# A layer kernel in which the GLU product moves from behind the attention to between its pairs of heads

## The chip, the cores and the metric

One core of one Trainium2 chip runs one kernel, launched once. The metric is the device time in microseconds (us) of that core, lower being better. Five engines work side by side, each through a program of its own in order: TensorE (PE), VectorE (DVE), ScalarE (ACT), GpSimd (POOL) and SyncE (SP), which here only issues DMAs. They wait for one another on semaphores only.

## The reference, cut to what matters

One layer: 256 prompt tokens and 8 sample tokens (264 columns, `NT`) share all weights. The first part is an attention over 16 heads in three branches beside a state-space layer (S5); then follow an output projection, a cross-attention and a retrieval of experts.

```python
# attention: 16 query heads of 64, 4 KV heads; compressed, selected and window branch
o = gates[:, :, 0] * o_c + gates[:, :, 1] * o_s + gates[:, :, 2] * o_w
# S5 group: 1024 channels
y = jax.nn.gelu(y)
y = y * jax.nn.sigmoid(y @ w_glu)          # the GLU product, 1024 x 1024
# merge_heads
o = concat([rms_norm(o_a, g_attn_out), rms_norm(o_s, g_ssm_out)]) @ w_out
```

For the samples, keys and values of 256 past positions come from a paged cache (`pool_ks`, `pool_vs`, and `pool_kc`, `pool_vc` for the compressed branch) and from a window buffer (`win_k`, `win_v`).

## The kernel before, in words

All activations lie transposed, channels on partitions, tokens along the row. Everything is fp32. `Z` (in `z_t`) holds the input projection in tiles of 128 channels, its tiles from `U0` on being the input of S5. `Y` holds the attention's output in tiles 0 to 7 and S5's in tiles 8 to 15.

**The ring.** Weights and cache pages pass through four slots of 1 MB (`ring`). The list `segs` fixes which load takes which slot, in order, and `users` what has to be done before the slot may be filled again: gemm tiles (`tile`), or the use of a sample's key pages (`dk_used`) or value pages (`dv_used`). Weights are loaded by SP, pages by POOL.

**The attention.** A unit is one head for one block of 128 queries (32 units), a pair is two units (16 pairs, 0 to 15). Pairs 0 to 7 see 128 keys in each of two branches, pairs 8 to 15 see 256. Of a unit, DVE adds the distance penalty to the scores and so empties their bank (`dve_unit`, L1040), takes the maximum, ACT takes the exponentials (`act_exp`), DVE scales them with one over their sum (L1062), PE transposes (`pe_turn`, L1080), ACT keeps the transposed (`act_keep`, L1088), and PE multiplies by the values (`pe_values`, L1108), after which ACT stores the result (`act_attended`). DVE's program takes the first half of unit u and the second half of unit u-1 interleaved. PE's loop takes for pair p: the scores of pair p+1 (L1023), the values of pair p-1, the two transposes of pair p. The scores of a pair wait until DVE has read the last unit of the pair before.

**Samples in the attention.** After every fourth unit DVE sums a sample's compressed values (`dve_sample_compress`, L832 to L838), eight times in all, at u = 2, 6, ... 30. After pairs 3, 7, 11 and 15 PE scores two samples each (`pe_sample_scores`, L1224).

**Behind the attention.** `pe_sample_turn` transposes the compressed values into four banks (L1234), ACT copies them, then PE does the GLU product in 8 tiles (L1247) while DVE and ACT do the samples' softmax (`dve_sample_weights`, `act_sample_scores`), ACT taking a sigmoid of each tile (L346). Then PE turns the samples' weights (L1254 to L1257), ACT copies them (L1275 to L1279) and `pe_sample_values` multiplies them by the samples' new values (L1343) and the pages (L1350, L1353). Beside these products DVE multiplies `Y` by the gate (L1330) and ACT squares it. Two norms and the product by `w_out` (L326) follow.

Of the kernel before, what the change touches and what calls it, by code (L numbers as in the profile page):

```python
# [16 lines left out]
ALU = mybir.AluOpType  # L17
# [6 lines left out]
P = 128  # L24
D = 2048
KT = D // P
TP, TS = 256, 8
# [104 lines left out]
def build(nc, A):  # L132
    with ExitStack() as ctx:
# [51 lines left out]
        segs = [("z", NZ), ("gate", 1), ("xk", 16), ("xv", 16), ("dk", 8), ("glu", 4), ("dv", 4), ("out", 16),  # L185
# [3 lines left out]
        full, start, at, fill = {}, {}, 0, {}  # L189
        users = []  # L190
        tiles_before, tiles = {}, 0
        for seg, n in segs:
            start[seg] = at
            gemm = seg not in ("dk", "dv", "mk", "mv")
            tiles_before[seg] = tiles
            for j in range(n):
                s = at % 4
                by = ("cache" if seg in nd else "full") + str(s)
                fill[by] = fill.get(by, 0) + 16 * nd.get(seg, 1)
                full[seg, j] = (s, by, fill[by])  # L200
                last = j | 1 if seg == "xv" else (j + 1) * per.get(seg, 1) - 1
                users.append(("tile", tiles + last + 1) if gemm else (seg + "_used", j + 1))
                at += 1
            tiles += n * per.get(seg, 1) if gemm else 0
# [20 lines left out]
        def sp_stream(sp):  # L225
# [4 lines left out]
            def stream(seg, src, cols=D):  # L230
                n = dict(segs)[seg]
                s0 = start[seg]
# [4 lines left out]
                for j in range(min(4, n)):  # L237
                    free(sp, s0 + j)
                    load(j, (s0 + j) % 4)
# [629 lines left out]
        GLU = m_t[:, 0:8 * NT].rearrange("p (t n) -> p t n", n=NT)  # L869

# [135 lines left out]
        SC = [s5s[:, 0:512], s5s[:, 512:1024], s5s[:, 1536:2048], m_t[:, 0:512]]  # L1006
        PT = [m_t[:, 512 + b * 512:1024 + b * 512] for b in range(DEEP_U)]
# [75 lines left out]
        def act_keep(act, u):  # L1083
            nk, b = unit(u)[4], u % DEEP_U
            act.wait_ge(S("att_t"), u + 1)
            if u >= DEEP_U:
                act.wait_ge(S("att_pv"), u - DEEP_U + 1)
            act.activation(PT[b][:, 0:2 * nk], bank[3 + u % 2][:, 0:2 * nk], ACT.Copy).then_inc(S("att_pt"), 1)  # L1088

        def pe_values(pe, pair):  # L1090
# [5 lines left out]
            if pair >= 2:  # L1096
                pe.wait_ge(S("att_o"), pair - 1)
            out = [bank[5 + pair % 2][64 * hh:64 * hh + 64, 0:P] for hh in range(2)]
# [4 lines left out]
            for r in range(2):  # L1103
                for k in range(n):
                    last = r == 1 and k == n - 1
                    for hh in range(2):
                        a = r * 256 + (2 * hp + hh) * HD
                        mm = pe.matmul(out[hh], lhsT=VN[:, k, a:a + HD],  # L1108
                                       rhs=PT[(2 * pair + hh) % DEEP_U][:, (r * n + k) * P:(r * n + k + 1) * P],
# [3 lines left out]

        def act_attended(act, pair):
            qb, hp, g = unit(2 * pair)[:3]
            act.wait_ge(S("att_pv"), 2 * (pair + 1))
            act.activation(Y[:, 4 * hp + g, qb * P:(qb + 1) * P], bank[5 + pair % 2][:, 0:P], ACT.Copy)\
# [4 lines left out]
        SS = x_t[:, 0:2 * (PAST + 1) + 16]  # L1122
        PZ = x_t[:, 544:1568].rearrange("p (m b n) -> p m b n", m=4, b=4)
# [55 lines left out]
        def pool_value_pages(pool):  # L1179
            for b in range(TS):  # L1180
                if b % 2 == 0:
                    free(pool, start["dv"] + b // 2)
# [1286 lines left out]
```

## Time and profile before

| | us |
|---|---|
| median of 3 runs | 2540.35 |
| lowest and highest | 2539.41, 2542.87 |
| profiled execution, its own time | 2541.34 |
| its span | 2539.1 |

| share of the span | |
|---|---|
| PE busy | 82% |
| DVE busy | 49% |
| POOL busy | 37% |
| ACT busy | 13% |

The profile takes the span in stages: the input projection and S5 up to some 500 us, the attention from there to 611, the GLU product and the samples' values to 671, two norms to 687, the output projection, cross-attention and queries to some 1160, and from there on the experts, in which the DMA is busy 97 to 99% of the time. Names are tiles of the program. A tile's name in a row (`sb_m_t`, `sb_ring`) tells the place, the line the operation. PEclk is the share of full speed that TensorE's clock was granted: 1.00 is 2.4 GHz, 0.50 is 1.2 GHz.

### The profile page before, as it was taken

The page shows a single profiled execution, that of the slowest core. Times are in us where ns is not written, and L with a number is a line of the kernel's source. Part 1 is how long each engine was busy: PE and PEld are TensorE (multiplying, and loading weights), DVE is VectorE, ACT ScalarE, POOL GpSimd, SP SyncE. Part 2 cuts the span into 40 slices and gives each one's busy share as a digit, 9 for nine tenths or more (in the row PEclk, how much of TensorE's full clock was granted, in tenths as well). Part 3 has the DMA queues.
Part 4 walks back from the last instruction along what each step waited for, and adds up shares of the span by engine and source line. Part 5 has one row for each costly group of instructions (what it writes and reads, how often), then busy time and mean ns, then how long its engine had stood idle before and what let it go on. Part 6 is the DMA issues. An engine that isn't in the chain of part 4 may idle for free.

```text
span 2539.1 us, 23561 instructions
## 1 busy us (share of the span) xinstructions
PE 2092.6 (82%) x7943; PEld 1290.4 (51%) x7943; DVE 1235.1 (49%) x2259; ACT 324.4 (13%) x806; POOL 951.1 (37%) x1050
## 2 busy tenths in 40 slices
PE   8999999967899997999927777777777777777776
PEld 6887778745587873888712222222222222222222
DVE  5103877575312011126895465554655656555445
ACT  1001111243100010021101001101011110111101
POOL 2003888461100000001484454454544544444453
PEclk9999999979899998999969999999999999999999
DMA  9343333352344469437999999999999999999997
GB/s 356 134 147 147 133 102 131 116 155 93 107 149 151 149 228 378 156 133 317 361 379 424 425 424 424 424 425 424 425 424 424 423 424 424 420 424 422 424 425 289
DMA packets 107292, 758.01 MB, mean 299 GB/s; under 512 B 12952, under 2 KB 12984, under 8 KB 17800
## 3 DMA queue, kind: packets, MB, share of 16 engines
q0 software_dynamic: 82720, 582.35, 55.9%
q1 hardware_dynamic: 24496, 174.71, 18.8%
q8 instruction: 39, 0.64, 0.1%
q14 instruction: 37, 0.30, 0.0%
HBM read 748.72 MB, written 12.48 MB: 300 GB/s over the span
## 4 chain that ended last, share of the span: by engine, by line
PE 46%; DMA 39%; DVE 6%; issue 4%; POOL 3%; ACT 1%; POOLq 0%; SPq 0%; DVEq 0%; ACTq 0%
DMA sb_m_t<-in_peer_v,sb_z_t 25%; PE bank L337 16%; PE bank L2130 8%; PE bank L326 6%; DMA sb_ring<-in_peer_v,sb_z_t 5%; DMA sb_mk_t<-in_peer_u,sb_z_t 5%; PE bank L688 4%; PE bank L681 4%; POOL sb_ring L1979 1%; DMA sb_ring<-in_peer_u,sb_z_t 1%; PE bank L1247 1%; DMA sb_ring<-in_mem_v 1%; DMA sb_mk_t<-in_peer_v,sb_z_t 1%; POOL sb_m_t L1979 1%; PE bank L1350 1%
## 5 line engine op out<-in xcount | busy, mean ns | idle before, releaser
L2130 PE MATMUL bank<-sb_ring,sb_con 128*128 128x512 f32 x976 | 460.3, 616 | 193.7 <-DMA sb_ring<-in_peer_v,sb_z_t 192.4
L2130 PEld LDWEIGHTS bank<-sb_ring,sb_con 128*128 128x128 f32 x976 | 179.9, 194 | 472.6 <-issue 262.5
L2094 DVE SCALAR_TENSOR_TENSOR sb_ring<-sb_ring,sb_y_t 128x2048 f32<-128x2048 f32 x108 | 246.9, 2291 | 182.2 <-DMA sb_ring<-in_peer_u,sb_z_t 180.2
L2130 PE MATMUL bank<-sb_mk_t,sb_con 128*128 128x512 f32 x488 | 227.0, 608 | 76.9 <-DMA sb_mk_t<-in_peer_v,sb_z_t 76.9
L2130 PE MATMUL bank<-sb_m_t,sb_con 128*128 128x512 f32 x488 | 227.0, 608 | 69.4 <-DMA sb_m_t<-in_peer_v,sb_z_t 69.4
L2116 ACT ACTIVATE sb_con<-sb_con,sb_h_t 128x128 f32<-128x128 f32 x240 | 95.1, 401 | 1062.7 <-PE bank L2130 989.7
L1979 POOL DMA_INDIRECT sb_ring<-in_peer_v,sb_z_t x132 | 146.6, 1110 | 221.4 <-PE bank L2130 190.6
L337 PE MATMUL bank<-sb_x_t,sb_ring 128*128 128x264 f32 x1024 | 228.2, 386 | 0.0
L337 PEld LDWEIGHTS bank<-sb_x_t,sb_ring 128*128 128x128 f32 x1024 | 194.6, 190 | 33.3
L2130 PEld LDWEIGHTS bank<-sb_mk_t,sb_con 128*128 128x128 f32 x488 | 88.3, 191 | 215.5 <-issue 104.6
L2130 PEld LDWEIGHTS bank<-sb_m_t,sb_con 128*128 128x128 f32 x488 | 88.4, 191 | 208.0 <-issue 103.1
L2094 DVE SCALAR_TENSOR_TENSOR sb_mk_t<-sb_mk_t,sb_y_t 128x2048 f32<-128x2048 f32 x54 | 123.8, 2292 | 142.4 <-DMA sb_mk_t<-in_peer_u,sb_z_t 142.4
L2094 DVE SCALAR_TENSOR_TENSOR sb_m_t<-sb_m_t,sb_y_t 128x2048 f32<-128x2048 f32 x54 | 123.9, 2295 | 137.6 <-DMA sb_m_t<-in_peer_u,sb_z_t 137.6
L1979 POOL DMA_INDIRECT sb_ring<-in_peer_u,sb_z_t x120 | 155.5, 1296 | 76.7 <-POOL sb_z_t L1999 36.8
L337 PE MATMUL bank<-sb_y_t,sb_ring 128*128 128x264 f32 x768 | 171.2, 386 | 0.0
L337 PEld LDWEIGHTS bank<-sb_y_t,sb_ring 128*128 128x128 f32 x768 | 145.9, 190 | 25.0
L1985 POOL COPY sb_z_t<-sb_z_t 128x8 int32<-128x8 int32 x5 | 2.2, 445 | 361.9 <-DVE sb_z_t L1888 356.9
L1979 POOL DMA_INDIRECT sb_mk_t<-in_peer_v,sb_z_t x66 | 70.6, 1070 | 152.4 <-PE bank L2130 142.4
L1979 POOL DMA_INDIRECT sb_m_t<-in_peer_v,sb_z_t x66 | 73.9, 1120 | 141.8 <-PE bank L2130 130.7
L681 PE MATMUL bank<-sb_m_t,sb_ring 128*128 128x256 f32 x512 | 116.4, 387 | 3.9 <-DMA sb_ring<-in_w_xk 3.9
L389 DVE TENSOR_TENSOR sb_h_t<-sb_h_t,bank 128x264 f32 x32 | 13.7, 429 | 215.4 <-PE bank L337 136.1
L688 PE MATMUL bank<-sb_ring,sb_m_t 128*128 128x256 f32 x512 | 118.3, 391 | 0.0
(446 smaller groups left out, 2744.5 us busy)
## 6 DMA issues: line engine op xcount, KB each, us to landing
sb_ring<-in_w_z SPq DMA_DIRECT2D x28, 1024.0 KB, 5.0
sb_ring<-in_w_xk SPq DMA_DIRECT2D x16, 1024.0 KB, 5.0
sb_ring<-in_w_xv SPq DMA_DIRECT2D x16, 1024.0 KB, 5.3
sb_ring<-in_w_out SPq DMA_DIRECT2D x16, 1024.0 KB, 4.9
sb_ring<-in_w_xq SPq DMA_DIRECT2D x16, 1024.0 KB, 4.9
sb_ring<-in_mem_k SPq DMA_DIRECT2D x16, 1024.0 KB, 7.2
sb_ring<-in_mem_v SPq DMA_DIRECT2D x16, 1024.0 KB, 8.6
sb_ring<-in_w_xo SPq DMA_DIRECT2D x16, 1024.0 KB, 5.0
```

Of the source, the lines that this page charges most:

```text
L326: mm = pe.matmul(bank[k % 4][:, 0:src.shape[2]], lhsT=R[:, s, t, :], rhs=src[:, t, :], start=(t == 0), stop=(t == kts - 1))
L337: mm = pe.matmul(bank[k][:, 0:src.shape[2]], lhsT=R[:, s, t, :], rhs=src[:, t, :], start=(t == 0), stop=(t == kts - 1))
L389: dve.tensor_tensor(at_, at_, bank[k][:, 0:NT], ALU.add).then_inc(S("evac"), 1)
L681: mm = pe.matmul(mem_bank(n), lhsT=R[:, s, t, :], rhs=M[:, t, :], start=(t == 0), stop=(t == KT - 1))
L688: mm = pe.matmul(mem_bank(n), lhsT=M[:, t, b * P:(b + 1) * P], rhs=R[:, s:s + 2, t, :], start=(t == 0), stop=(t == KT - 1))
L1247: mm = pe.matmul(bank[n % 4][:, 0:NT], lhsT=R[:, s, n % 2 * 8 + t, :], rhs=Y[:, 8 + t, :], start=(t == 0), stop=(t == 7))
L1350: pe.matmul(bank[5][rows, 0:256], lhsT=PZ[:, m, b // 2, c:c + 32], rhs=ring[:, s * D + b % 2 * 1024 + m * 256:s * D + b % 2 * 1024 + (m + ...
L1979: pool.indirect_dma_start(SLOT[slot], None, A[table], bass.IndirectOffsetOnAxis(IXS[half][:, k:k + 1], 0))\
L1985: pool.tensor_copy(IXS[half], EIX[0][:, g:g + NSLOT]).then_inc(S("ixs"), 1)
L2094: dve.scalar_tensor_tensor(out=SLOT[k], in0=SLOT[k], scalar=1.0, in1=XN[blk], op0=ALU.mult, op1=ALU.mult, accum_out=ACTV[:, bass.ds(i * 4 ...
L2116: act.activation(DIAG[j], ident, ACT.Copy, scale=WGT[blk][:, bass.ds(i * 4 + (j + col - blk * SLOTS), 1)])\
L2130: mm = pe.matmul(bank[b0 + q][:, :], lhsT=DIAG[j], rhs=SLOT[k][:, q * 512:(q + 1) * 512], start=start, stop=stop)
```

## The change

The eight tiles of the GLU product go between the pairs: tile n behind the transposes of pair `GLU_AT[n]`, into bank 6, which the values no longer use (they all go to bank 5). ACT only copies each tile; one sigmoid over all 2112 columns stands behind the attention. The samples are scored behind pairs 2, 6, 9 and 12, their compressed values are summed after other units (`COMPRESSED_AT`), transposed one bank at a time from pair 13 on, and the samples' softmax is done by DVE after units 27 and 30 and by ACT at unit 28. Its buffers move to the rows of `z_t` that only S5 read, and to `x_t` and `m_t`; the transposed probabilities have three buffers instead of four. In the ring the GLU weights and the key pages alternate.

```diff
-        segs = [("z", NZ), ("gate", 1), ("xk", 16), ("xv", 16), ("dk", 8), ("glu", 4), ("dv", 4), ("out", 16),
+        segs = [("z", NZ), ("gate", 1), ("xk", 16), ("xv", 16), ("glu", 4), ("dk", 8), ("dv", 4), ("out", 16),
...
+            if seg == "glu":
+                tiles_before["dk"] = tiles
+                order = [x for j in range(n) for x in (("glu", j), ("dk", 2 * j), ("dk", 2 * j + 1))]
...
-        SC = [s5s[:, 0:512], s5s[:, 512:1024], s5s[:, 1536:2048], m_t[:, 0:512]]
-        PT = [m_t[:, 512 + b * 512:1024 + b * 512] for b in range(DEEP_U)]
+        SC = [s5s[:, 0:512], s5s[:, 512:1024], s5s[:, 1536:2048], x_t[:, 4112:4624]]
+        PT = [m_t[:, 2112 + b * 512:2624 + b * 512] for b in range(3)]
...
         def act_keep(act, u):
-            if u >= DEEP_U:
-                act.wait_ge(S("att_pv"), u - DEEP_U + 1)
+            if u >= 3:
+                act.wait_ge(S("att_pv"), u - 2)
...
+        GLU_AT = (0, 1, 3, 4, 7, 8, 10, 11)
+        SCORED_AT = (2, 6, 9, 12)
+        COMPRESSED_AT = (3, 5, 11, 13, 17, 19, 23, 25)
+        TURNED_AT = (13, 14, 15, 16)
+
+        def pe_glu(pe, n):
+            if n == 0:
+                pe.wait_ge(S("y_gelu"), 1)
+                pe.wait_ge(S("c_d"), 6)
+            pe.wait_ge(S("evac"), tiles_before["glu"] + n)
+            s = arrived(pe, "glu", n // 2)
+            for t in range(8):
+                mm = pe.matmul(bank[6][:, 0:NT], lhsT=R[:, s, n % 2 * 8 + t, :], rhs=Y[:, 8 + t, :],
+                               start=(t == 0), stop=(t == 7))
+            mm.then_inc(S("tile"), 1)
+
+        def act_glu(act, n):
+            act.wait_ge(S("tile"), tiles_before["glu"] + n + 1)
+            act.activation(GLU[:, n, :], bank[6][:, 0:NT], ACT.Copy).then_inc(S("evac"), 1)
...
+        def pe_sample_turn(pe, n):
+            if n == 0:
+                pe.wait_ge(S("evac"), tiles_before["glu"] + 8)
+                pe.wait_ge(S("cmp_s"), COMPRESSED_V * TS)
+            else:
+                pe.wait_ge(S("dec_act"), n)
...
         def act_sample_scores(act):
+            act.wait_ge(S("dec_pe"), 5)
             act.wait_ge(S("dec_dve"), 12)
+            act.wait_ge(S("att_pv"), UNITS)
...
+            act.activation(GLU_RAW, GLU_RAW, ACT.Sigmoid).then_inc(S("glu_s"), 1)
             act.wait_ge(S("o_ssm"), 1)
...
             for pair in range(UNITS // 2 + 1):
                 if pair + 1 < UNITS // 2:
                     pe_scores(pe, pair + 1)
+                if pair in TURNED_AT:
+                    pe_sample_turn(pe, TURNED_AT.index(pair))
                 if pair:
                     pe_values(pe, pair - 1)
                 if pair < UNITS // 2:
                     pe_turn(pe, 2 * pair)
                     pe_turn(pe, 2 * pair + 1)
-                    if pair % 4 == 3:
-                        pe_sample_scores(pe, pair // 4)
-            pe_sample_turn(pe)
+                    if pair in GLU_AT:
+                        pe_glu(pe, GLU_AT.index(pair))
+                    if pair in SCORED_AT:
+                        pe_sample_scores(pe, SCORED_AT.index(pair))
+                else:
+                    pe_sample_weights(pe)
...
-                if u >= 4 and u % 2 == 0:
-                    act_attended(act, (u - 4) // 2)
+                if u >= 3 and u % 2:
+                    act_attended(act, (u - 3) // 2)
+                if u % 2 == 0 and u // 2 - 1 in GLU_AT:
+                    act_glu(act, GLU_AT.index(u // 2 - 1))
+                if u % 2 == 0 and u // 2 - 1 in TURNED_AT:
+                    act_sample_turn(act, TURNED_AT.index(u // 2 - 1))
+                if u == 28:
+                    act_sample_exp(act)
...
                 dve_unit(dve, u)
-                if u % 4 == 2:
-                    dve_sample_compress(dve, u // 4)
-            dve_sample_weights(dve)
+                if u in COMPRESSED_AT:
+                    dve_sample_compress(dve, COMPRESSED_AT.index(u))
+                if u == 27:
+                    dve_sample_scores(dve)
+                if u == 30:
+                    dve_sample_weights(dve)
+            dve_sample_out(dve)
```

Lines of the changed program are 5 to 27 higher than those before. On PE around pair 7, before (L1080 are the transposes, L1224 the sample scores, L1023 the scores of pair 9's units one pair ahead, L1101 and L1108 the values):

```order
L1080 MATMUL bank<-sb_con,sb_s5s 128x128 [waits s_att_pt,s_att_w]
L1080 MATMUL bank<-sb_con,sb_s5s 128x128
L1080 MATMUL bank<-sb_con,sb_m_t 128x128 [waits s_att_pt,s_att_w]
L1080 MATMUL bank<-sb_con,sb_m_t 128x128
L1224 MATMUL bank<-sb_ring,sb_x_t 32x512 [waits s_cmp_s,s_cache3,s_cache2]
...
L1023 MATMUL bank<-sb_z_t 128x256 [waits s_att_m]
L1023 MATMUL bank<-sb_z_t 128x256 x3
L1101 MATMUL bank<-sb_x_t 64x128 [waits s_att_o,s_att_pt]
```

And at the same place now (L1086 transposes, L1132 the GLU tile, L1029 the scores, L1107 and L1114 the values):

```order
L1086 MATMUL bank<-sb_con,sb_s5s 128x128 [waits s_att_pt,s_att_w]
L1086 MATMUL bank<-sb_con,sb_s5s 128x128
L1086 MATMUL bank<-sb_con,sb_x_t 128x128 [waits s_att_pt,s_att_w]
L1086 MATMUL bank<-sb_con,sb_x_t 128x128
L1132 MATMUL bank<-sb_y_t,sb_ring 128x264 [waits s_full2,s_evac]
L1132 MATMUL bank<-sb_y_t,sb_ring 128x264 x7
L1029 MATMUL bank<-sb_z_t 128x256 [waits s_att_m]
L1029 MATMUL bank<-sb_z_t 128x256 x3
L1107 MATMUL bank<-sb_x_t 64x128 [waits s_att_o,s_att_pt]
```

A GLU tile stands where the sample scores stood, between a pair's transposes and the next scores. On PE behind the last pair's values, before (L1234 turns compressed values, L1247 is the GLU product, L1254 turns the samples' weights):

```order
L1108 MATMUL bank<-sb_m_t,sb_c_st 64x128 x8
L1234 MATMUL bank<-sb_con,sb_x_t 15x128 [waits s_att_o]
L1234 MATMUL bank<-sb_con,sb_x_t 15x128 x15
L1247 MATMUL bank<-sb_y_t,sb_ring 128x264 [waits s_y_gelu,s_evac,s_att_pt,s_full0,s_dec_dve,s_dec_act]
...
L1254 MATMUL bank<-sb_con,sb_x_t 128x128 [waits s_dec_dve,s_evac]
L1254 MATMUL bank<-sb_con,sb_x_t 128x128 x3
```

And now (L1264 is the fourth bank of compressed values, L1278 to L1281 the weights, L1370 the new values):

```order
L1264 MATMUL bank<-sb_con,sb_x_t 15x128 [waits s_dec_act]
L1264 MATMUL bank<-sb_con,sb_x_t 15x128 x3
L1107 MATMUL bank<-sb_x_t 64x128 [waits s_att_o,s_att_pt]
L1107 MATMUL bank<-sb_x_t 64x128
L1114 MATMUL bank<-sb_m_t,sb_c_st 64x128 x8
L1278 MATMUL bank<-sb_con,sb_z_t 128x128 [waits s_dec_dve,s_att_pt]
L1278 MATMUL bank<-sb_con,sb_z_t 128x128 x3
L1279 MATMUL bank<-sb_con,sb_z_t 15x128
L1281 MATMUL bank<-sb_con,sb_x_t 8x128 x2
L1370 MATMUL bank<-sb_x_t 128x256 [waits s_dec_act]
```

Nothing stands between the last values and the samples' weights any more. On ACT at unit 16 now (L1075 the exponentials, L1094 the transposed probabilities, L1138 the copy of a GLU tile, L1143 the stored result); before, the third row was not there:

```order
L1075 ACTIVATE sb_s5s,sb_small<-sb_s5s,sb_small 128x256
L1094 ACTIVATE sb_m_t<-bank 128x256 [waits s_att_pv,s_att_t]
L1138 ACTIVATE sb_m_t<-bank 128x264 [waits s_tile]
L1075 ACTIVATE sb_s5s,sb_small<-sb_s5s,sb_small 128x256 [waits s_att_m]
L1075 ACTIVATE sb_s5s,sb_small<-sb_s5s,sb_small 128x256
L1094 ACTIVATE sb_m_t<-bank 128x512 [waits s_att_pv,s_att_t]
L1143 ACTIVATE sb_y_t<-bank 128x128 [waits s_att_pv]
```

The exponentials of unit 17 stand behind the copy of the GLU tile.

## Rows read from the trace of the kernel before

**Rows 1.** The page: span, busy time, and DMA share in 40 slices.
```profile
span 2539.1 us, 23561 instructions
...
DMA  9343333352344469437999999999999999999997
```

**Rows 2.** Chain of waits, 484 to 692 us: start, us, what.
```profile
614.79 28.76 PE bank L1247 x128
...
646.30 1.12 PE bank L1343 x4
...
650.77 3.55 PE bank L1350 x8
...
661.81 1.84 PE bank L1350 x8
```

**Rows 3.** Timeline, a compress among units: start, us, what, [idle before <-releaser].
```profile
566.59 0.68 DVE L1040 SCALAR_TENSOR_TENSOR sb_s5s<-sb_con,bank 128x512 f32<-128x512 f32 x1
...
568.86 1.41 DVE L832 TENSOR_TENSOR sb_b_st<-sb_ring,sb_wcmp 128x256 f32<-128x256 f32 x4
...
571.66 0.68 DVE L1040 SCALAR_TENSOR_TENSOR sb_m_t<-sb_con,bank 128x512 f32<-128x512 f32 x1
...
572.40 2.08 PE L1023 MATMUL bank<-sb_z_t 64*128 64x256 f32 x8 [2.75 <-DVE sb_m_t L1040]
```

**Rows 4.** Timeline, DVE in the first, fifth, seventh and last of the units.
```profile
504.99 0.42 DVE L1040 SCALAR_TENSOR_TENSOR sb_s5s<-sb_con,bank 128x256 f32<-128x256 f32 x1 [3.97 <-PE bank L1023]
...
511.30 0.42 DVE L1040 SCALAR_TENSOR_TENSOR sb_s5s<-sb_con,bank 128x256 f32<-128x256 f32 x1
...
515.70 0.41 DVE L1040 SCALAR_TENSOR_TENSOR sb_s5s<-sb_con,bank 128x256 f32<-128x256 f32 x1
...
603.24 0.73 DVE L1062 TENSOR_SCALAR sb_m_t<-sb_m_t,sb_small,sb_gn 128x256 f32<-128x256 f32 x2
```

**Rows 5.** Windows, one of 4 us; the columns stand in its first row.
```profile
core 0: us, PE busy (x) PEld busy (x) DVE busy (x) ACT busy (x) POOL busy (x), PEclk, DMA share, GB/s
...
652.00:656.00 4.00, 4.00 (x10) 1.23 (x9) 0.00 (x0) 0.00 (x0) 0.00 (x0) 0.50 0.14 43
```

**Rows 6.** Timeline, PE and ACT in a pair with 256 keys, full clock.
```profile
592.53 1.13 PE L1023 MATMUL bank<-sb_z_t 64*128 64x256 f32 x8
...
594.34 1.04 PE L1108 MATMUL bank<-sb_m_t,sb_c_st 128*64 128x128 f32 x16
...
595.32 0.66 PE L1080 MATMUL bank<-sb_con,sb_s5s 128*128 128x128 f32 x4
```

**Rows 7.** Chain of waits, the second sample scores.
```profile
577.90 2.80 PE bank L1224 x22
```

**Rows 8.** Timeline, the samples' softmax and its neighbours.
```profile
610.50 0.69 DVE L1294 TENSOR_TENSOR sb_x_t<-bank,sb_con 128x512 f32<-128x512 f32 x1 [6.53 <-PE bank L1108]
...
615.12 0.27 DVE L1314 MEMSET sb_x_t<- 15x256 f32 x1
...
616.05 0.17 DVE L1316 TENSOR_SCALAR sb_small<-sb_small 128x3 f32<-128x3 f32 x1 [0.65 <-ACT sb_x_t L1267]
...
617.43 0.36 DVE L1326 TENSOR_SCALAR sb_x_t<-sb_con,sb_x_t 128x8 f32<-128x8 f32 x2
```

**Rows 9.** Timeline, ACT's pieces.
```profile
612.72 2.02 ACT L1264 ACTIVATE sb_b_st<-bank 15x512 f32<-15x512 f32 x4 [2.01 <-PE bank L1234]
...
618.74 1.28 ACT L346 ACT_TABLE_LOAD   x1 [2.72 <-PE bank L1247]
...
646.49 2.24 ACT L273 ACTIVATE sb_m_t<-sb_y_t 128x528 f32<-128x528 f32 x4 [0.24 <-DVE sb_y_t L1330]
```

**Rows 10.** POOL's timeline: page loads before and beside a compress.
```profile
539.49 0.94 POOL L1176 DMA_INDIRECT sb_ring<-in_pool_vc,sb_idx_i  x1 [0.30 <-issue]
540.74 2.15 POOL L1176 DMA_INDIRECT sb_ring<-in_pool_ks,sb_idx_i  x1 [0.30 <-issue]
```

More of the change, by code:

```diff
@@ L188, in build @@
         per = {"glu": 2}
-        full, start, at, fill = {}, {}, 0, {}
+        full, pos, at, fill = {}, {}, 0, {}
         users = []
@@ L192, in build @@
         for seg, n in segs:
-            start[seg] = at
             gemm = seg not in ("dk", "dv", "mk", "mv")
             tiles_before[seg] = tiles
-            for j in range(n):
-                s = at % 4
[L198 to L202, printed above, removed]
+            tiles += n * per.get(seg, 1) if gemm else 0
+            order = [(seg, j) for j in range(n)]
+            if seg == "glu":
+                tiles_before["dk"] = tiles
+                order = [x for j in range(n) for x in (("glu", j), ("dk", 2 * j), ("dk", 2 * j + 1))]
+            elif seg == "dk":
+                order = []
+            for name, j in order:
+                s = at % 4
+                by = ("cache" if name in nd else "full") + str(s)
+                fill[by] = fill.get(by, 0) + 16 * nd.get(name, 1)
+                full[name, j], pos[name, j] = (s, by, fill[by]), at
+                last = j | 1 if name == "xv" else (j + 1) * per.get(name, 1) - 1
+                by_tile = name not in ("dk", "dv", "mk", "mv")
+                users.append(("tile", tiles_before[name] + last + 1) if by_tile else (name + "_used", j + 1))
                 at += 1
-            tiles += n * per.get(seg, 1) if gemm else 0
             if seg == "gate":
@@ L237, in stream @@
                 for j in range(min(4, n)):
-                    free(sp, s0 + j)
-                    load(j, (s0 + j) % 4)
+                    free(sp, pos[seg, j])
+                    load(j, pos[seg, j] % 4)
                     if seg == "z" and j == 0:
@@ L1095, in pe_values @@
                 pe.wait_ge(S("c_pt"), 2)
-            if pair >= 2:
-                pe.wait_ge(S("att_o"), pair - 1)
-            out = [bank[5 + pair % 2][64 * hh:64 * hh + 64, 0:P] for hh in range(2)]
+            if pair:
+                pe.wait_ge(S("att_o"), pair)
+            out = [bank[5][64 * hh:64 * hh + 64, 0:P] for hh in range(2)]
             n = nk // P
@@ L1116, in act_attended @@
             act.wait_ge(S("att_pv"), 2 * (pair + 1))
-            act.activation(Y[:, 4 * hp + g, qb * P:(qb + 1) * P], bank[5 + pair % 2][:, 0:P], ACT.Copy)\
+            act.activation(Y[:, 4 * hp + g, qb * P:(qb + 1) * P], bank[5][:, 0:P], ACT.Copy)\
                 .then_inc(S("att_o"), 1)
-        SS = x_t[:, 0:2 * (PAST + 1) + 16]
-        PZ = x_t[:, 544:1568].rearrange("p (m b n) -> p m b n", m=4, b=4)
-        PZC = x_t[0:NC, 1568:1824].rearrange("p (b n) -> p b n", b=4)
+        SS = z_t[:, U0 * NT:U0 * NT + 2 * (PAST + 1) + 16]
+        PZ_RAW, PZC_RAW = z_t[:, 6368:7392], m_t[0:NC, 3648:3904]
+        PZ = PZ_RAW.rearrange("p (m b n) -> p m b n", m=4, b=4)
+        PZC = PZC_RAW.rearrange("p (b n) -> p b n", b=4)
         PTN = x_t[0:TS, 1824:2080]
@@ L1327, in dve_sample_weights, with dve_sample_out @@
             assert do.n == 19
-            dve.wait_ge(S("evac"), tiles_before["out"])
+        def dve_sample_out(dve):
+            dve.wait_ge(S("glu_s"), 1)
             dve.tensor_tensor(Y[:, 8:16, :], Y[:, 8:16, :], GLU, ALU.mult).then_inc(S("o_ssm"), 1)
```

85 lines of the change are left out of this document (36 added, 49 removed).

## The prediction

> **What bounds the kernel now.** I began with the page [rows 1]: from some 1160 us the DMA is busy 97 to 99% of the time with the experts' rows. That stage is not touched, and it starts when the work before it ends, so microseconds won at 500 to 690 us should come out at the end one for one. Next the chain of waits over that stretch [rows 2]: the GLU product stands on it as one block of 28.76 us, all PE, between the attention and the samples' values. The last scaling of the attention ends at 603.24 + 0.73 = 603.97 [rows 4], and the samples' product begins with the new values at 646.30 [rows 2]: 42.3 us.
>
> In the attention itself PE, DVE and ACT take turns. It lasts from 504.99 to 603.97 [rows 4], 99.0 us for 30 units. The timeline shows what a compress costs [rows 3]: DVE goes from the head of unit 22 to that of unit 23 in 571.66 - 566.59 = 5.07 us, of which the compress is 571.66 - 568.86 = 2.80, and PE sits idle for 2.75 us until DVE has read the next bank. So eight times DVE works on a sample's values while PE has nothing. A GLU tile is 28.76 / 8 = 3.6 us of PE at 2.4 GHz. That is the cover that the change looks for: 3.6 us of PE beside 2.8 us of DVE.
>
> **The tail.** Removed: the turning of 16 blocks, four ACT copies, the GLU product, and the sample scores of the last pair. What is left from the last scaling to the new values: transposes 0.66 [rows 6], ACT's keep about 0.6, one of four copies of a turned bank (2.02 / 4 = 0.5 [rows 9]) and 0.5 of turning ahead of the last values, values 1.5 (0.44 + 1.04, the latter in [rows 6]), the samples' weights turned 1.0, copied 1.2, and the semaphores between, which I take from the gaps of 0.1 to 0.3: 6.8 us. The tail falls by 42.3 - 6.8 = 35.5 us. The late sigmoid costs nothing: a table load of 1.28, a sigmoid of 2112 columns that I put at 2.2 like the four squares over as many columns, DVE's product at 2.4, then those squares at 2.24 [rows 9]: 8.1 us beside samples' values of some 24. What is late next is those values.
>
> **The attention, pair by pair.** Take the head of DVE's odd unit as zero. PE turns the second unit (0.66), does the tile (3.6) and then the scores that DVE's next even unit needs (1.13 with 256 keys [rows 6], 0.7 with 128); with 0.3 for semaphores they are there at 5.7 or 5.0. DVE needs 2.2 or 1.6 for its unit and 2.8 for the compress, 5.0 or 4.4. So PE is last, by 0.6. The first of two neighbouring pairs costs that. Behind it PE's values and transposes come late, ACT keeps them late, and the exponentials stand behind ACT's copy of the tile, which costs DVE about 1.1 us in the second pair; there DVE with its compress is last and hides the tile. Both come to the same length, 8.1 us a pair with 256 keys and 6.8 with 128. Where one stands alone it is bare: tile 3 (behind pair 3, with no compress) and the compress behind unit 13. A bare pair with 128 keys is 515.70 - 511.30 = 4.4 us [rows 4]. Sample scores take 2.8 to 3.0 at full clock [rows 7] in a place where DVE has a unit to do.
>
> Sum at full clock from the head of unit 2: three pairs with tile and compress 3 x 6.8; pair 3 with the tile alone 6.7; pairs 2 and 6 with sample scores 6.0 and 6.4; the pair with a bare compress 6.0; four pairs with 256 keys, tile and compress 4 x 8.1; pair 9 with sample scores 7.1. That is 85.0 up to unit 26. Then the softmax of the samples. DVE's part was in the shadow of the GLU product and now stands in its queue ahead of unit 28: 615.39 - 610.50 = 4.9 us [rows 8]; everything of unit 28 and after is behind it, and PE waits for those. It starts when the last sample scores are done, 3.8 us after the head of unit 27: 2.2 + 3.8 + 4.9 = 10.9. ACT's three exponentials and a copy push unit 29 by 0.8: 6.3. The weights, 617.79 - 616.05 = 1.75 [rows 8], stand between units 30 and 31: 7.9 to the end. In all 110.1, against 99.0: the attention grows by 11.1 us.
>
> **The clock.** At full clock the change gives 35.5 - 11.1 = 24.4 us. But the scores of [rows 3] took 2.08 us, right behind PE's idle 2.75, where others took 1.13 [rows 6]: half clock after idleness. Seven of the eight compresses leave no such gap now, so I expect fewer drops; the first pairs, the bare compress and the units from 27 on, where PE waits for DVE's softmax, keep them. Where PE is last each costs its work once more. I charge 5 us, between 0 and the 35 of the second rival.
>
> The samples' values are themselves split: 3.55 us for eight matmuls before 659 us, 1.84 after [rows 2], and at 652 to 656 PE is busy all 4.00 us at a granted 0.50 [rows 5]. I keep what the trace has, 24 us, and add 0.5 because the turn now comes in cold. The bounds: 8 groups with their companion at 2.4 us each is 19, at 4.5 each 36, so from 5 less to 12 more.
>
> The Trainium skill, "TensorE: Matmul & The Clock Gate", in the part on the clock gate, says that PE is slow by default and that sustained activity releases it. By that rule those values would run at 2.4 GHz almost throughout and the stage be 5 us shorter. The row of 652 to 656 us contradicts it: busy throughout, and still at half. The sum goes by the row.
>
> **Loads.** The ring order moves the second sample's pages behind the last memory tile: POOL can issue them from about 503.2, its seven issues take 8.3, and they land some 3 us later, near 515; DVE wants them near 515.4. The others have 2 to 5 us to spare. I charge nothing.
>
> **Sum.** -35.5 + 11.1 + 5 + 0.5 = -18.9. The profiled execution took 2541.34, 1.0 more than the median, so it gives 2522.4, and the median of the runs 2521.5. I say 2521.5.
>
> **Rivals.** First, *PE at full clock*: with the gaps filled the clock stays up through the attention, perhaps through the values: 24 to 30 us less, 2511 to 2516. For it: the gaps of [rows 3] are what the tiles fill. Against it: the softmax at unit 27 opens a gap of its own, and the row at 652 us. Chance 0.15.
>
> Second, the one that ends on the other side, *tiles at half clock*. If most tiles run at 1.2 GHz, each takes 7.2 us, and with its scores at 2.08 PE is last by 5 us and more instead of 0.6: 4.4 a tile, 35 over eight, and 5 more in the sample scores. That gives 35.5 - 11.1 - 40 = -16, so 2556. It decides from six of eight tiles on: six lose 26 us, more than the 24 won. For it: the clock was halved in much of the attention. Against it: what went before each drop was PE waiting for a compress, which now has a tile beside it. Chance 0.06, and 0.03 for a draw.
>
> Third, *page loads come late*. POOL's page loads take 0.94 us each but 2.15 where one falls beside a compress [rows 10]. The Trainium skill, "SBUF — State Buffer", says in its warning on DMAs from GpSimd that some DVE operations lock GpSimd out of a shared port while it writes descriptors. The row agrees as to the length. With five late samples at 2 to 3 us each: 10 to 12 less won, 2532. Against it: only one or two of seven issues were stretched. Chance 0.16, together with any mixture of it and half-clock tiles that leaves a gain under 12 us.
>
> That the change doesn't do what it says is hard to see: the order puts each tile where it claims, and nothing remains between the last values and the samples' weights.
>
> **How the numbers follow.** The forecast has 0.60, from 2514 to 2529. The rival below has 0.15, late loads 0.16, the draw 0.03 and slower 0.06. Leaving out half of the fast rival and all from 2533 on gives 2512 to 2533. Faster by more than 0.2% (5 us, what the measurement can tell from none) is 0.60 + 0.15 + 0.16 = 0.91; 0.03 and 0.06 for the others.
>
> **What would show it.** In the profile after: (1) from the last scaling of unit 31 to the first matmul on the new values under 8 us; (2) the stretch from unit 2 to there 107 to 119 us; (3) the tiles at 3.6 us, at most two or three at 7, and PE's waits on DVE's heads much shorter; (4) DVE idle under 1 us ahead of each compress, or the loads were late; (5) the samples' values 19 to 29 us, ending with the same 15 us of norms; (6) all later stages as long as before. If (1) holds and the gain is under 12 us, the attention has eaten it and (2) will say so.

## The result

The kernel before took 2540.35 us (median of 3, 2539.41 to 2542.87), the changed one 2513.48 us (median of 3, 2510.33 to 2515.27). The ratio is 0.9886, with an interval of 0.9872 to 0.9899: 29 us less by the ratio, 27 by the medians. The forecast was 18.9 us less. The gain was real and larger than forecast; the first rival's case (24 to 30 us, "2511 to 2516") came true.

In the profiled execution of the changed kernel the span fell from 2539.1 us [rows 1] to

```profile
span 2511.6 us, 23547 instructions
...
DMA  9344333253344487438999999999999999999996
```

The stage of the experts' rows is as saturated as before (DMA row) and only starts earlier. DVE at the start and end of the attention, in the timeline, answers to [rows 4] (the start is the head of unit 2, the third unit, in both kernels; the prediction counts from there too); behind it stands the chain of waits of the changed kernel, which answers to [rows 2]:

```profile
504.93 0.42 DVE L1046 SCALAR_TENSOR_TENSOR sb_s5s<-sb_con,bank 128x256 f32<-128x256 f32 x1 [3.81 <-PE bank L1029]
...
612.74 0.74 DVE L1068 TENSOR_SCALAR sb_x_t<-sb_x_t,sb_small,sb_gn 128x256 f32<-128x256 f32 x2
```

```profile
618.69 0.58 PE bank L1278 x4
...
620.81 1.12 PE bank L1370 x4
621.93 1.84 PE bank L1377 x8
...
638.65 1.84 PE bank L1377 x8
640.49 0.55 PE bank L1380 x2
641.04 3.77 PE bank L288 x16
...
656.55 3.58 PE bank L331 x15
```

The GLU's block of 28.76 us is off the chain. The attention runs from 504.93 to 612.74 + 0.74 = 613.48, which is 108.6 us (before 99.0). The new values start at 620.81, 7.3 us later (before 42.3). All eight groups of the samples' values take 1.84 us, none 3.55 as at 650.77 in [rows 2]; the stage takes 641.04 - 621.93 = 19.1 us, where before it took 671.36 - 647.42 = 23.9. The norms behind it take 15.5 us in both, and the out product starts at 656.55 instead of 686.88. So +9.6 - 35.0 - 4.8 = -30.2, which the difference of 30.3 confirms.

Behind that point both kernels do the same work. These are windows over the same stages of the changed kernel (out, xq, cross attention, memory values, xo, queries); columns: length, PE busy, granted clock, DMA share, GB/s:

```profile
656.55:776.17 119.62, 114.87 (x515) 0.99 0.42 144
776.17:893.54 117.37, 116.79 (x512) 0.98 0.41 141
893.54:948.51 54.97, 51.20 (x436) 1.00 0.86 332
948.51:983.53 35.02, 21.26 (x100) 0.65 1.01 423
983.53:1102.04 118.51, 116.24 (x515) 0.99 0.43 151
1102.04:1109.16 7.12, 7.12 (x49) 0.76 0.15 64
```

and of the kernel before:

```profile
686.88:809.52 122.64, 117.89 (x515) 0.97 0.41 140
809.52:925.70 116.18, 115.60 (x512) 0.99 0.41 143
925.70:980.38 54.68, 51.06 (x436) 1.00 0.86 334
980.38:1014.25 33.87, 21.40 (x101) 0.65 1.01 423
1014.25:1131.38 117.13, 114.87 (x514) 1.00 0.45 157
1131.38:1136.84 5.46, 5.46 (x49) 1.00 0.22 92
```

A stage is shorter or longer by 0.3 to 3 us, and in four of the six by as much as the granted clock differs: out 3.0 shorter at 0.99 against 0.97, the last 1.7 longer at 0.76 against 1.00. The lead is 30.3 at 656, 33.3 at 776 and 27.7 at 1109, and the end is 27.5 earlier. The work of these stages is the same in both kernels; where their half-clock moments fall is not. Executions of one program differ too: the ratios below compare medians, while the windows, chains and timelines are each of one execution.

### The profile page after: what moved, and what is told of

It is laid out like the page before. It is cut to its first block, busy times and chain, and to the rows that moved or that the text cites. A ratio compares the mean times of both kernels' runs of the same rounds, so it can differ in the third digit from the quotient of the medians.

```text
span 2511.6 us, 23547 instructions
## 1 busy us (share of the span) xinstructions
PE 2073.6 (83%) x7943; PEld 1279.9 (51%) x7943; DVE 1235.5 (49%) x2259; ACT 324.2 (13%) x806; POOL 950.4 (38%) x1050
## 4 chain that ended last, share of the span: by engine, by line
PE 46%; DMA 42%; DVE 5%; issue 4%; POOL 2%; ACT 1%; POOLq 0%; SPq 0%; DVEq 0%; ACTq 0%
DMA sb_m_t<-in_peer_v,sb_z_t 20%; PE bank L342 16%; DMA sb_mk_t<-in_peer_v,sb_z_t 15%; PE bank L2173 8%; PE bank L331 5%; PE bank L693 4%; PE bank L686 4%; DMA sb_mk_t<-in_peer_u,sb_z_t 3%; DMA sb_ring<-in_w_z 1%; DMA sb_ring<-in_mem_v 1%; POOL sb_ring L2022 1%; PE bank L1132 1%; POOL sb_m_t L2022 1%; DMA sb_ring<-in_mem_k 1%; DMA sb_ring<-in_peer_v,sb_z_t 1%
## 5 line engine op out<-in xcount | busy, mean ns | idle before, releaser
L342 PEld LDWEIGHTS bank<-sb_x_t,sb_ring 128*128 128x128 f32 x1024 | 194.6, 190 | 33.3
```

What stands on the lines that cost most here:

```text
L342: mm = pe.matmul(bank[k][:, 0:src.shape[2]], lhsT=R[:, s, t, :], rhs=src[:, t, :], start=(t == 0), stop=(t == kts - 1))
```

## The experiments

Two theories. **Clock and cover**: an idle PE lowers its own clock, so a tile beside a compress hides it and also keeps PE at 2.4 GHz. **Plain work**: PE bounds the attention anyway, and the clock comes as it likes. All comparisons below are with the kernel before; the changed kernel has 0.9886 there. I call "up to the out product" the time from the head of unit 2 to the first matmul of out, from the profile: 181.9 us before, 151.6 after. Its granted clock is read in three windows, here of the kernel before:

```profile
505.00:540.00 35.00, 23.75 (x170) 0.71 0.67 215
540.00:575.00 35.00, 22.78 (x164) 0.78 0.30 87
575.00:600.00 25.00, 19.22 (x178) 0.89 0.23 85
```

The clock has two levels, 2.4 and 1.2 GHz (1 and 0.5), so the time at half clock is 2 x (1 - clock) x length: 20.3 + 15.4 + 5.5 = 41 us of 95. The changed kernel has 3.5:

```profile
505.00:540.00 35.00, 29.62 (x220) 1.00 0.78 275
540.00:575.00 35.00, 28.35 (x218) 0.95 0.36 113
575.00:600.00 25.00, 21.12 (x168) 1.00 0.53 150
```

**1. Dummy tiles in the kernel before.**

```
+                    if pair % 2 == 0:
+                        pe_filler(pe, 8, 6)      # 8 matmuls, identity x 128x264, into bank 6
```

> The kernel before with eight dummy tiles of the GLU tile's size (8 matmuls of 128x264 with the identity, results unread) behind pairs 0, 2, ... 14 of the attention, and all pairs' values in one bank so that the dummies have one; the GLU itself stays where it was. It adds 8 x 3.6 = 28.8 us to PE and takes nothing away. Theory (PE has 22 us of idle time there, behind VectorE's compressed sums, and idle time also costs clock): the stretch from unit 2 to the last scaling grows from 99.0 us by 0 to 10 us, a third of the 28.8 or less, and its granted clock rises. Rival (PE bounds the attention anyway, the tiles' place makes no difference): it grows by 20 to 29 us, 2560 to 2569 us in all.

Ratio 0.9973 (0.9961 to 0.9984): with 28.8 us of useless work added to PE, the kernel was **7 us faster**. The attention went from 99.0 to 94.6 us. The same windows of this run:

```profile
505.00:540.00 35.00, 28.69 (x229) 1.00 0.66 218
540.00:575.00 35.00, 30.41 (x236) 1.00 0.29 84
575.00:600.00 25.00, 22.33 (x188) 1.00 0.22 85
```

No half clock at all, and this is no accident of one execution: over the whole span the mean granted clock was 0.970 to 0.977 in this run's ten executions, and 0.960 to 0.966 in the 25 of the kernel before beside them. In its timeline the filler ends in the next scores without a gap, and the scores take 1.14, not 2.08 behind an idle 2.75 [rows 3]:

```profile
567.07 3.73 PE L1536 MATMUL bank<-sb_h_t,sb_con 128*128 128x264 f32 x16
570.72 1.14 PE L1023 MATMUL bank<-sb_z_t 64*128 64x256 f32 x8
```

Plain work is out (it said +20 to 29), and even my expectation of 0 to +10 was too cautious: the sign is that of a gain.

**2. Its control**, one bank for all pairs' values and no dummies.

```
-            out = [bank[5 + pair % 2][64 * hh:64 * hh + 64, 0:P] for hh in range(2)]
+            out = [bank[5][64 * hh:64 * hh + 64, 0:P] for hh in range(2)]
```

> The kernel before with all pairs' values in one bank and no dummy tiles: the control of the run with dummies. Theory: each pair's values wait for the copy of the pair before, which was done long before, so 0 to +2 us. Rival: the copy is late at each pair, about +0.5 us x 15 = +7 us, and the dummies' run must be read against this one.

Ratio 1.0009 (1.0000 to 1.0019), attention 100.5. The bank costs 1.5 us there at most, the clock stays low (0.959 to 0.964 in ten executions), and the dummies' gain is their own.

**3. Fillers in the pause ahead of the samples' values**, kernel before.

```
+            pe_filler(pe, 1, 7)                  # behind the GLU product
...
+            pe_filler(pe, 3, 7)                  # ahead of the new-values matmul
```

> The kernel before with four filler matmuls (identity by 128x264, results unread): one behind the GLU's product waits and three ahead of the new-values matmul, where PE pauses before the samples' values. Theory (the pause is what lowers the granted clock in the first 10 us of the samples' values): that stretch runs at full clock, 23.9 us become about 19, and the kernel gains 3 to 5 us. Rival (the samples' small matmuls draw the lower clock themselves, or the moment is drawn): the stretch stays at 23 to 24 us, and the kernel is between the same and 1.5 us slower for the fillers.

The windows over these values, first of this run, then of the kernel before:

```profile
645.00:665.00 20.00, 20.00 (x85) 1.00 0.62 204
```

```profile
645.00:659.00 14.00, 12.80 (x34) 0.63 0.45 138
659.00:671.00 12.00, 12.00 (x52) 1.00 0.55 188
```

The stage took 19.1 us instead of 23.9, and the time up to the out product fell by 3.9. The gain in the whole, 0.9991 (0.9982 to 1.0001), is 2 us and not resolved. So the same small matmuls can run at full clock from the first on; that it was the fillers which brought this rests on one profiled execution, and on run 4, which goes the other way.

**4. One more wait ahead of the same values**, in the changed kernel.

```
             pe.wait_ge(S("dec_act"), 9)
+            pe.wait_ge(S("glu_s"), 1)
```

> The changed kernel with one more wait of PE ahead of the samples' values, for ScalarE's sigmoid of the GLU, which keeps PE idle for 2 to 4 us there. Theory (the pause ahead of the samples' values lowers the clock in them): their first 10 us run at half clock, so the stretch goes from 19.1 to about 24 us and the kernel loses the 2 to 4 us and about 5 more, 6 to 9 us. Rival (the clock there doesn't follow from the pause): only the 2 to 4 us are lost.

The wait grew to 4.56 us, and behind it the clock fell:

```profile
624.26 2.04 PE L1371 MATMUL bank<-sb_x_t 8*128 8x256 f32 x4 [4.56 <-ACT sb_m_t L1301]
626.23 3.33 PE L1378 MATMUL bank<-sb_ring,sb_z_t 128*32 128x256 f32 x8
629.50 0.61 PE L1381 MATMUL bank<-sb_b_st,sb_m_t 15*32 15x256 f32 x2
```

The group at 626.23 takes 3.33 instead of 1.91 in the timeline (1.84 in the chain) and the new values 2.04 instead of 1.12. Direction right, size not: half clock until 629.5 only, 5.3 us lost up to the out product. Over all it lost 10 us (0.9926, 0.9909 to 0.9942), of which 1.9 stood already ahead of unit 2 and the rest lies in later stages.

**5. No compressed sums in the attention**, in the kernel before and in the changed one; the samples' compressed scores are of zeros.

```
-            dve_compress(do, ..., CKS[:, :, SAMPLES[n], :], 2)
+            do(dve.memset(CKS[:, :, SAMPLES[n], :], 0.0))
```

> The kernel before without VectorE's compressed sums of the samples in the attention (one clearing of the same tile in their place, so the samples' compressed scores are of zeros). Theory: PE's idle time there, 22 us, goes, and with it the half-clock stretches behind it: the attention falls from 99 to 72 to 78 us. Rival (the half clock comes whatever PE waits for): only 15 to 18 us go, to 81 to 84 us, and the share of half clock stays.

> The changed kernel without VectorE's compressed sums of the samples in the attention (one clearing in their place). Theory (the tiles cover most of them): the attention falls from 108.6 us by 8 to 12 us (the bare one behind unit 13, 2.8 us, the second half of the pairs with tiles, where VectorE comes last, and one half-clock stretch), against 20 us or more in the kernel before. Rival (they still bound the attention): 15 us or more fall.

Before: attention 99.0 to 69.9, so 29.1 us less, over the 21 to 27 expected (ratio 0.9878, 0.9861 to 0.9894). Changed: 108.6 to 103.1, only 5.5 less (ratio 0.9872, 0.9856 to 0.9888), under the expected 8 to 12. The pair of runs prices the move. Without the sums, tiles and softmax cost 103.1 - 69.9 = 33.2 us, more than the 28.8 of the tiles alone; with them, 9.6. The difference of 23.6 us is what PE's idling behind DVE had cost and what the tiles took back, its clock included. Over all it is the same: without the sums the two kernels cannot be told apart (0.9878 and 0.9872), so nearly the whole gain of the change hangs on the idling.

**6. Tiles of half size**; each leaves out half of its sum.

```
-            for t in range(8):
+            for t in range(4):
```

> The changed kernel with GLU tiles of 4 matmuls instead of 8 (each leaves out half of its sum): 8 x 1.8 = 14.4 us less for PE at full clock. Theory (half of the tiles stand beside VectorE's compressed sums, where PE was not last by more than 0.6 us): 7 to 10 us less than the changed kernel. Rival 1 (PE bounds every pair): 13 to 15 us less. Rival 2 (with shorter tiles PE waits again and loses clock): under 5 us less.

Nothing won: ratio 0.9891 (0.9875 to 0.9908), attention 109.0 against 108.6, though PE has 14.4 us less to do. The windows:

```profile
505.00:540.00 35.00, 25.25 (x188) 0.90 0.79 275
540.00:575.00 35.00, 28.62 (x197) 0.81 0.36 109
575.00:600.00 25.00, 20.15 (x168) 0.93 0.52 147
```

Half clock is back to 7.0 + 13.3 + 3.5 = 24 us. The timeline shows one such place: PE waits, and the sample scores that take 1.48 us at full clock take 2.78.

```profile
520.17 0.69 PE L1086 MATMUL bank<-sb_con,sb_s5s 128*128 128x128 f32 x2 [2.86 <-DVE sb_s5s L1068]
520.79 2.78 PE L1251 MATMUL bank<-sb_ring,sb_x_t 128*32 128x512 f32 x8
```

The second of the two rivals named there was right. All four executions of this run had a mean granted clock of 0.966 to 0.968, the seven of the changed kernel (here and in run 9) 0.970 to 0.974, so this too is more than one execution's course.

**7. The samples' softmax behind the attention again**, tiles left inside.

```
-                if u == 27:
-                    dve_sample_scores(dve)
-                if u == 30:
-                    dve_sample_weights(dve)
+            dve_sample_scores(dve)
+            dve_sample_weights(dve)
```

> The changed kernel with the samples' softmax (VectorE's 4.9 us at unit 27, ScalarE's exps, VectorE's weights at unit 30) done behind the attention instead of inside; tiles and the thirteenth pair's scoring stay. Theory by terms: the attention gets shorter by about 5 us (the gap at unit 27) and the tail from the last scaling to the new-values matmul longer by 8 to 10 us, so +3 to +6 us, and the samples' values fall to half clock behind the pause, another +3 to +5: +6 to +11 us in all. Rival (only the GLU tiles' move is worth anything): within 2 us of the changed kernel.

Attention 105.4 (3.1 less), tail 10.3 (2.9 more), values 21.1 (2.0 more; a pause of 3.55 us stands some us ahead of them), first part +2.8 in all; ratio 0.9894 (0.9878 to 0.9911), not told apart from the changed kernel. The first GLU tile, 90 us ahead of anything that this edit touches, ran at half clock in this execution:

```profile
507.25 5.42 PE L1132 MATMUL bank<-sb_y_t,sb_ring 128*128 128x264 f32 x16
```

In the changed kernel it took 3.74, and the pair is 1.7 us shorter there. Without that, by subtraction, the attention would be 4.8 less (the 5 expected) and the first part 4.5 longer. My +6 to +11 was still too much: the tail grew by 2.9 instead of 8 to 10, because DVE's chain begins while PE and ACT still turn, copy and multiply for the last pair, so it isn't bare. The softmax's move inside brings 3 to 5 us by this profile and none that the ratios resolve; the GLU's move brings the rest.

**8. Tile 3 behind pair 5; two clearings at unit 15; both.**

```
-        GLU_AT = (0, 1, 3, 4, 7, 8, 10, 11)
+        GLU_AT = (0, 1, 4, 5, 7, 8, 10, 11)
...
+                if u == 15:
+                    dve_sample_clear(dve)        # the two memsets, taken out of dve_sample_scores
```

> The changed kernel with the GLU tile of pair 3 behind pair 5 instead, where a compressed sum stands bare (PE idle 2.8 us, then a half-clock stretch of 3.4 us). Theory: the tile goes into the gap, so pair 3 falls by 3.6 us less what its exp waits show, and pair 6 grows by about 0.8; the half-clock stretch behind the gap goes (1.7 us): 3 to 5 us less. Rival (the tile is only moved, PE has as much to do): within 1 us.

> The changed kernel with VectorE's two clearings of the samples' weights (0.6 us each) at unit 15, where VectorE is idle for 4.4 us, instead of at the head of the softmax at unit 27, which keeps the next head of VectorE late. Theory: unit 27's gap shrinks by their 1.2 us: 1.0 to 1.5 us less, and more if the half-clock stretch behind the gap goes. Rival: the gap's end is set by ScalarE's copy or by PE, and nothing changes.

> The changed kernel with both edits, the tile of pair 3 behind pair 5 and the two clearings at unit 15. Theory: the gains add, 4 to 6 us less than the changed kernel. Rival (one gap less only moves where the half clock falls): the gain in the attention is given back behind it, within 2 us.

Ratios 0.9905 (0.9891 to 0.9918), 0.9891 (0.9873 to 0.9908) and 0.9901 (0.9888 to 0.9915). Up to the out product the profiles give 150.8, 149.0 and 150.3 against 151.6. With the clearings alone, attention and tail are 4.0 us shorter and the samples' values, begun at half clock, 1.6 longer; none of it shows over all. With the tile moved, the stretch at 546 us ran at full clock as the theory has it, but the first tile, which stands 19 us ahead of the edit, at half (5.43 us from 507.31 on). Here the granted clock differs from the changed kernel's already at 240 to 280 us (0.96 and 0.95 against 1.00), where no edit reaches. The other run with the tile moved has both marks too (5.42 us from 507.00 on). By subtraction the move itself brings about 2 us in the attention, under the 3 to 5 expected.

**9. The changed kernel again, and with its two long waits filled.** Seven filler matmuls stand between the two turns of pairs 6 and 13; those of pair 13 write over the compressed values that were just turned into the same bank for the first two samples.

```
                     pe_turn(pe, 2 * pair)
+                    if pair in (6, 13):
+                        pe_filler(pe, 7, {6: 4, 13: 8}[pair])
                     pe_turn(pe, 2 * pair + 1)
```

> The changed kernel itself once more, as the partner of the two runs beside it. Its first measurement was 0.9886 of the kernel before; another execution should agree within 0.002, that is 5 us, and its profile shows how much of the clock's course is drawn anew in each execution.

> The changed kernel with seven filler matmuls (identity by 128x264, results unread; 7 x 0.45 = 3.2 us at full clock) in each of the two places where TensorE still waits over 3 us for VectorE: between the two turns of pair 6 (behind the bare compressed sum) and of pair 13 (behind the samples' softmax). They fill waits of 3.8 and 3.7 us and take nothing away. Theory (idle time of PE is what lowers the clock behind it): the half-clock stretches at 546 and 601 to 607 us go, so the attention gets 3 to 6 us shorter although PE does more, and the kernel takes 2506 to 2511 us by the same comparison. Rival (the clock falls somewhere else instead, or is drawn): within 1.5 us of the changed kernel.

> The changed kernel with the same two groups of fillers and VectorE's two clearings at unit 15. Theory: the gains of both add, 5 to 8 us less than the changed kernel, about 2503 to 2508 us; the filler of pair 13 then lies in a wait that is 1.2 us shorter, so up to 0.8 us of it may show. Rival: the fillers only move the half-clock stretches to a later stage, and only the 1 to 2 us of the clearings stay.

The repetition: 0.9881 (0.9864 to 0.9897), and its profile has the half-clock moments where the first had them (from 546, 601 and 611 us on), 151.5 up to the out product. These two executions agree, but that is no rule. The four of this run took 2508.69 to 2514.76 us at a mean granted clock of 0.974 to 0.970, and the five with the clearings alone (run 8) 2506.93 to 2517.27 at 0.973 to 0.969. A part of the clock's course is drawn with each execution, as the half-clock stretches of runs 7 and 8 ahead of their edits also suggest. With fillers, in the three windows:

```profile
505.00:540.00 35.00, 29.55 (x220) 1.00 0.79 275
540.00:575.00 35.00, 31.38 (x245) 1.00 0.40 121
575.00:600.00 25.00, 22.77 (x175) 1.00 0.53 152
```

Full clock, attention 106.2 instead of 108.6, tail 6.0 instead of 7.3, 148.0 up to the out product: 3.5 less with 6 us more work. But the ratio is 0.9888 (0.9872 to 0.9905), and with the clearings as well 0.9891 (0.9873 to 0.9910); there the attention was 105.2 us and the samples' values fell back to 22.3. The local part of the theory holds, the promised 2506 us does not. The profiled execution with fillers was also the fastest of its four, 2510.16 us; the other three took 2513.10 to 2514.43. Run 8's profile of the clearings is the fastest of its five likewise. What these profiles save is the gain of a good execution as much as of the edit.

**10. Real tiles where the dummies stood.**

```
+        GLU_AT = (0, 2, 4, 6, 8, 10, 12, 14)
+        SCORED_AT = (3, 7, 11, 15)
+        COMPRESSED_AT = (2, 6, 10, 14, 18, 22, 26, 30)
+        TURNED_AT = ()                           # the samples' turns behind the last values
```

> The changed kernel with its GLU tiles behind pairs 0, 2, ... 14, VectorE's compressed sums and the sample scores where the kernel before has them (behind units 2, 6, ... 30 and pairs 3, 7, 11, 15), so that a tile stands beside every compressed sum and never beside two in a row, and the samples' turns and softmax behind the attention. The run with dummies in these places had an attention of 94.6 us without a half-clock stretch; the changed kernel has 108.6. Theory (where each cover stands decides what it hides, and a full cover keeps the clock up): attention 95 to 98 us, tail from the last scaling to the new-values matmul 15 to 19 us instead of 7.3 (the samples' turns, softmax and weights are bare there), so 0 to 5 us less than the changed kernel up to the samples' values, and less still if these keep the full clock. Rival (the attention with real tiles, ScalarE's copies of them and three instead of four buffers of kept weights costs as much anywhere): attention 104 us or more, 5 us or more slower than the changed kernel.

> The same with VectorE's two clearings of the samples' weights at unit 16 instead of ahead of the softmax: 1.2 us off the tail, in which VectorE's chain is bare, and 1.2 us in a unit of the attention without a compressed sum, where VectorE may be last. Theory: between 1.2 us less and none. Rival: no difference.

Slower than the changed kernel: 0.9918 (0.9904 to 0.9932) and 0.9915 (0.9901 to 0.9929). The attention took 106.0 and 103.9 us instead of 95 to 98, about what the rival named there has (104 or more), but not for its reason. Here are the pages that the prediction's third rival feared, in the timeline of DVE:

```profile
535.92 1.43 DVE L837 TENSOR_TENSOR sb_b_st<-sb_ring,sb_wcmp 128x256 f32<-128x256 f32 x4 [5.93 <-DMA sb_ring<-in_win_k]
...
565.33 1.44 DVE L837 TENSOR_TENSOR sb_b_st<-sb_ring,sb_wcmp 128x256 f32<-128x256 f32 x4 [2.97 <-DMA sb_ring<-in_win_k]
```

All waits of this kind sum to 9.6 us, and to 9.3 in the second run; without them 96.4 would be left, as the dummies promised. That is a subtraction, not a run. The ring hands out its slots in the order GLU, page, page; with the tiles spread out, a slot of weights is given back one to three pairs later. The turns and the softmax, now bare, make the tail 16.1 us, and from within its pause of 3.98 us the granted clock is 0.51, from 622 to 643 us. (This profile is of the slowest of five executions, 2530.01 us; the others took 2519.81 to 2525.00.) The version that was to beat both beat only the kernel before.

## Why the prediction was right and wrong

**The tail, right.** Forecast 42.3 to 6.8, measured 7.3: -35.0 for -35.5. The late sigmoid was hidden as worked out (1.28 + 1.96, DVE's product 2.36, squares 2.24, all beside PE's values).

**The pairs at full clock, right in form and 4 us too long.** The first pairs came out at 6.7 and 6.6 us (forecast 6.8), pairs 5 and 6 at 6.9 and 6.1 (6.8 and 6.0), the four heavy ones at 7.3, 7.6, 8.1 and 7.8 (8.1), the one with the softmax at 10.6 (10.9), the next at 5.4 (6.3) and the last at 8.7 (7.9). The pair of 4.4 us [rows 4] that served as the bare one was partly at half clock; in run 1 the same pair takes 3.6. The sum said 110.1; with nearly no half clock (run 9) the attention is 106.2. So about +7 instead of +11.

**The clock in the attention, charged at twice its size.** I charged 5 us on top. The changed kernel against run 9 shows 2.4 (108.6 against 106.2), though run 9 has 6 us more work in its waits. Together these two terms are 16.1 forecast and 9.6 measured: 6.5 of the 11.4 us between forecast (18.9 less) and measurement (30.3 less) up to the out product. The cause was named rightly (drops follow idleness, seven of eight gaps go). The 41 us of half clock in the kernel before are not a term that was forgotten: the 110.1 is a length at full clock, set against the measured 99.0, and holds their going already. Run 1 shows that going and the cover together, 28.8 us more work in 4.4 us less time; it does not divide the two.

**The samples' values, the step whose mechanism failed.** "The sum goes by the row": a PE that was busy all 4.00 us at a granted 0.50 [rows 5] was read as a property of this stream, and 24.5 us were kept. They took 19.1: 5.3 of the 11.4 us (the tail gave 0.5 back). The stream is not slow by itself: in run 3 the same matmuls, entered from a busy PE, ran at 1.00 throughout, and [rows 2] had them at 1.84 us already at 661.81. The row was right about its moment and said nothing about the stage; it lay inside a slow stretch that had begun before it. A part of the 4.8 us is luck: behind the same pause of 1.20 us this stage took 19.1 us in the repetition and with fillers, but 20.7 in run 6 and with the clearings alone, and 22.3 with both (run 9). None of these came to 24.5.

The Trainium skill, "TensorE: Matmul & The Clock Gate", in its part on the clock gate, has activity as what releases a clock that is low by default; by that rule I had worked out 5 us less for this stage and set it aside. Measured were 4.8, and the sum would have been right to go by the rule. The trace agrees as to that size. It doesn't account for run 10, where PE was busy with this stream for all 14.79 us from 627.81 to 642.60, at a granted 0.50.

**Loads, right with little to spare.** DVE waited 0.36 us for pages at 534.54, nowhere else in the changed kernel. Run 10 shows how near that was.

**The later stages, wrong in detail.** They were not "as long as before": the windows above are up to 3.0 us shorter and up to 1.7 longer, 2.7 us in sum against the change.

**The signs.** (1) to (5) all came out inside their bounds (tail 7.3, attention 108.6, tiles 3.6, wait for pages 0.36, values 19.1), and the forecast was still 8 to 10 us too high. They were too wide to tell it from its first rival.

**The rivals.** The first took place, with its mechanism, and got 0.15; [rows 3] spoke for it, and the softmax gap that was held against it exists (PE idle 3.67 us at 601.67, then half clock) and cost little. Tiles at half clock did not happen in this execution (in runs 7 and 8 one of eight did); on the tiles' line stand min, median and max in ns of all their 128 matmuls:

```profile
L1132 PE MATMUL bank<-sb_y_t,sb_ring x128: 386/386/401, 507.3 to 587.1; 128*128 128x264 f32 x128
```

Late loads did not happen in this kernel either.

**What stays open.** A pause of 1.20 us stands ahead of the new values in both kernels; before, half clock followed, and after it did not, and among the variants with the same pause it followed in some (run 6, the clearings) and not in others. Longer pauses there (3.55, 3.98 and 4.56 us) were followed by half clock each time. What besides the last pause decides, what ends a slow stretch while PE is busy, and how much is drawn with the execution was not separated. Nor was it shown where runs 8 and 9 lost the 1 to 4 us that they had won by 656 us: their intervals of 0.13 to 0.19% don't resolve them, and executions of one program lie up to 10 us and more apart.

## What to carry over

Work moved into an engine's idle time is priced twice: by what it adds, and by the clock that the idleness had cost. When a stage is at half clock, look at what PE did before the stage, not at the stage, before carrying its duration over to a kernel in which that has changed. Test a placement first with dummy work in the kernel before: eight filler tiles said in one run that there was room for 28.8 us. And look at how far the executions of one program lie apart before you read a few us from one profile.

## What the runs showed of the hardware

Adding 28.8 us of useless matmuls made the kernel 7 us faster (0.9973), and taking 14.4 us of matmuls out of the changed one made it no faster (109.0 against 108.6 us of attention, half clock up from 3.5 to 24 us of 95). The mean granted clocks say the same over many executions: 0.970 to 0.977 with the dummies against 0.960 to 0.966, and 0.966 to 0.968 with half tiles against 0.970 to 0.974. The half-clock moments fell at the same places in two executions of one program, but executions of one program also differed by up to 10 us with the mean granted clock (2506.93 us at 0.973, 2517.27 at 0.969), and three runs (7, and two of 8) had a tile at half clock 19 to 90 us ahead of their edits. Stages that were not edited, up to 480 us behind those that were, came out 3.0 us shorter to 1.7 longer. A stream of small matmuls was busy at half clock for 14.79 us in one run and at full clock throughout in another. All this makes a profiled difference of 2 to 4 us at one place a poor forecast of the whole.
